# FFNs that open with gate and up together, two mixer-output panels taken bank by bank, and one group of sums moved behind a norm's factor

## The diff under test

Three edits. (1) `ada_sum(5)`, eight matmuls for modulation group 5, moves from before the sums of norm 1 to behind that norm's factor, writes to bank 0 instead of bank 6, and two short filler matmuls become one; the wait of the up product for `mod5_ready` goes. (2) Both FFNs open with `gate_up_first`: for each chunk of h, gate and up product together (in FFN 1 the chunk's sums of squares too, now in bank 2). (3) The last two mixer-2 output panels are merged: both panels for one bank, then for the next; VectorE's last weight splits ahead of FFN 1 are partly moved before the last y is scaled, partly behind the additions to x.

```diff
-        NSUM3, NRM3 = ps[0][:, 0:2], ps[1][:, 0:SEQ]
+        NSUM3, NRM3 = ps[2][:, 0:2], ps[3][:, 0:SEQ]
...
# ScalarE
-            split.ahead(nth("wout", 3))
+            split.ahead(nth("wout", 4))
             y_high(3)
-            for n in range(4, KC):
-                split.ahead(nth("wout", n))
+            split.ahead(nth("wout", KC - 1))
...
# VectorE
-            modulate(5, tell="mod5_ready")
+            modulate(5)
...
             y_inverse(3)
-            split.ahead(nth("wout", 3))
+            split.ahead(nth("wout", 4))
             y_scaled(3)
             y_low(3)
-            for n in range(4, KC):
-                split.ahead(nth("wout", n))
+            split.ahead(nth("wout", 5))
...
             low3(KC - 2)
             low3(KC - 1)
+            split.ahead(nth("wout", KC - 1))
             ffn(1)
...
# TensorE
-            ada_sum(5)
             sums(1)
             keep_awake(ps[4], 1)
             factor(1)
-            keep_awake(ps[4], 1)
+            ada_sum(5)
...
+                def gate_up_first():
+                    for what in "gu":
+                        await_split(m0 + f_pos(what, 0))
+                    for n, k in enumerate(X_ORDER if f == 1 else range(KC)):
+                        pe.wait_ge(s("h_lo"), 8 + 16 * f + n + 1)
+                        for what, bank in (("g", bank_of(f, 0)), ("u", UP[0])):
+                            hi, lo = hi_lo(m0 + f_pos(what, 0), k * P, P)
+                            T.matmul(bank[:, :], hi, h2[:, k, :, :].rearrange("p a b -> p (a b)"), start=(n == 0),
+                                     stop=False, skip_group_check=True)
+                            ins = T.matmul(bank[:, 0:SEQ], lo, h_hi[:, k, :], start=False, stop=(n == KC - 1),
+                                           skip_group_check=True)
+                            if n == KC - 1:
+                                ins.then_inc(panel_used, 1)
+                        if f == 1:
+                            sums3(n, k)
...
-                gate_up(0)
+                gate_up_first()
...
+            def wout_last():
+                for n in (KC - 2, KC - 1):
+                    await_split(nth("wout", n))
+                pe.wait_ge(s("y_lo"), KC)
+                for x in range(0, KC, 2):
+                    for n in (KC - 2, KC - 1):
+                        for c in X_ORDER[x:x + 2]:
+                            ins = product(ACC2[c // 2][:, SEQ * (c % 2):SEQ * (c % 2) + SEQ], hi_lo(nth("wout", n), c * P, P),
+                                          mxp(Y_ROWS[n]), False, n == KC - 1, shared=True)
+                        if x == KC - 2:
+                            ins.then_inc(panel_used, 1)
+                        elif n == KC - 1:
+                            line(ins, "wout_done")
...
-            for n in range(1, KC):
-                if n % 2 and n < 6:
+            for n in range(1, KC - 2):
+                if n % 2:
...
+            wout_last()
```

More of the change, by code:

```diff
@@ L379, in build, with mod_sums_of @@
         YSUM = ps[6][:, 128:136]
+        def mod_sums_of(g):
+            return ps[0][:, 0:KC + WIDE] if g == 5 else ps[6][:, KC * g:KC * g + KC + WIDE]
         NWIDE = ps[7][:, 0:SEQ].rearrange("p (t a) -> p t a", a=P)
@@ L1158, in modulate @@
                 dve.wait_ge(s("mod_sum"), g + n - 2)
-                line(V.tensor_tensor(mod[:, g:g + n, :].rearrange("p a b -> p (a b)"), MOD[:, 8 * g:8 * (g + n)],
+                line(V.tensor_tensor(mod[:, g:g + n, :].rearrange("p a b -> p (a b)"), mod_sums_of(g)[:, 0:KC * n],
                                      va[:, 8 * g:8 * (g + n)], add), tell)
@@ L1809, in ada_sum @@
                 for c in range(KC):
-                    ins = T.matmul(ps[6][:, KC * g + c:KC * g + c + WIDE], ada_acc(g)[:, c * P:(c + 1) * P], ones[:, 0:WIDE],
+                    ins = T.matmul(mod_sums_of(g)[:, c:c + WIDE], ada_acc(g)[:, c * P:(c + 1) * P], ones[:, 0:WIDE],
                                    start=True, stop=True)
@@ L2115, in gate_up @@
                             pe.wait_ge(s(freed_by), J - 1 + i * 2)
[L2116 to L2121, removed]
+                        for k in range(KC):
+                            if middle is not None and what == "g" and k == KC // 2:
                                 middle()
                             hi, lo = hi_lo(m, k * P, P)
-                            T.matmul(bank[:, :], hi, h2[:, k, :, :].rearrange("p a b -> p (a b)"), start=(n == 0),
+                            T.matmul(bank[:, :], hi, h2[:, k, :, :].rearrange("p a b -> p (a b)"), start=(k == 0),
                                      stop=False, skip_group_check=True)
-                            ins = T.matmul(bank[:, 0:SEQ], lo, h_hi[:, k, :], start=False, stop=(n == KC - 1),
+                            ins = T.matmul(bank[:, 0:SEQ], lo, h_hi[:, k, :], start=False, stop=(k == KC - 1),
                                            skip_group_check=True)
-                            if f == 1 and j == 0 and what == "u":
-                                sums3(n, k)
                         ins.then_inc(panel_used, 1)
@@ L2252, in wout_panel @@
                         pe.wait_ge(s(free_name(l)), freed[l][1])
-                for c in (X_ORDER if n == KC - 1 else range(KC)):
+                for c in range(KC):
                     if c == KC // 2 and middle is not None:
@@ L2256, in wout_panel @@
                     ins = product(ACC2[c // 2][:, SEQ * (c % 2):SEQ * (c % 2) + SEQ], hi_lo(m, c * P, P), mxp(k),
-                                  n == 0 and c % 2 == 0, n == KC - 1, shared=True)
-                    if n == KC - 1 and c % 2 and c != X_ORDER[-1]:
-                        line(ins, "wout_done")
+                                  n == 0 and c % 2 == 0, False, shared=True)
                 ins.then_inc(panel_used, 1)
+            def wout_last():
[11 more added lines that the diff above has]
+                            line(ins, "wout_done")
             pe.wait_ge(s("qk_ready"), 7)
```

## What the kernel has to compute

```python
# first block
mod = (silu(c) @ w_ada + b_ada)[:, None, :]          # six groups of 1024
sh1, sc1, gt1, sh2, sc2, gt2 = split(mod, 6)         # gt2 is group 5
x = x + gt1 * _hybrid_mixer(...)                     # ends in merged @ w_o
h = _rmsnorm(x, g_ffn) * (1.0 + sc2) + sh2           # norm 1
x = x + gt2 * ((silu(h @ w_gate) * (h @ w_up)) @ w_down)   # FFN 0, 22 feature steps
# second block
x = x + mixed @ w_out                                # mixer 2 output, 8 panels of 128 rows
gu = rms_norm(x, norm_ffn) @ w_gate_up               # norm 3, FFN 1
x = x + (silu(gu[..., :D_FF_2]) * gu[..., D_FF_2:]) @ w_down
```

## The kernel as it stood

| | us |
|---|---|
| median of three runs | 801.86 (801.17 to 805.5) |
| span of the profiled execution | 804.7 |
| TensorE busy (PE) | 756.7 (94%) |
| VectorE busy (DVE) | 556.2 (69%) |
| ScalarE busy (ACT) | 439.4 (55%) |
| share of PE in the chain that ended last | 83% |

### Its profile

One profiled execution on the slowest core, in us unless ns is written; L12 is line 12 of the kernel. 1 busy time (PEld: TensorE's weight loads), 2 busy tenths in 40 slices (PEclk: granted clock), 3 DMA queues, 4 the chain that ended last, 5 costly groups with the idle time before them and its releaser, 6 DMA issues.

```text
span 804.7 us, 14677 instructions
## 1 busy us (share of the span) xinstructions
PE 756.7 (94%) x5312; PEld 690.9 (86%) x5312; DVE 556.2 (69%) x1071; ACT 439.4 (55%) x831; POOL 62.7 (8%) x94
## 2 busy tenths in 40 slices
PE   3699999999999999999999999979899999999997
PEld 2599897899997999999999898767797999999997
DVE  3976449897996866666666856369774877777773
ACT  5337466666645655544554646477655654555552
POOL 7001011000445000000000020000000000000000
PEclk9799999999999999999999999899899999999999
DMA  9987797888895567656667294423153766666531
GB/s 294 333 218 240 190 224 219 275 273 267 256 308 150 149 193 201 189 167 198 182 189 161 55 260 125 119 79 92 41 156 100 212 176 195 180 188 192 170 102 53
DMA packets 186934, 148.24 MB, mean 184 GB/s; under 512 B 13663, under 2 KB 171297, under 8 KB 186873
## 3 DMA queue, kind: packets, MB, share of 16 engines
q1 hardware_dynamic: 183008, 143.61, 60.9%
q10 hardware_dynamic: 2232, 3.03, 2.0%
q0 software_dynamic: 1648, 1.00, 0.5%
HBM read 146.29 MB, written 1.36 MB: 183 GB/s over the span
## 4 chain that ended last, share of the span: by engine, by line
PE 83%; DVE 8%; ACT 5%; issue 2%; DMA 1%; ACTq 0%; POOL 0%; DVEq 0%; POOLq 0%
PE ps L2124 20%; PE ps L1762 14%; PE ps L1763 14%; PE ps L1764 14%; PE ps L2126 10%; DVE w_lo L1132 2%; ACT w_hi L692 1%; DMA arena<-in_x 1%; PE ps L2203 1%; PE ps L2006 1%; PE ps L1828 1%; PE ps L1810 1%; PE ps L2028 1%; PE ps L1993 1%; DVE sq L1273 1%
## 5 line engine op out<-in xcount | busy, mean ns | idle before, releaser
L1132 DVE TENSOR_TENSOR w_lo<-raw,w_hi 128x1024 fp32r<-128x1024 f32 (+3 forms) x223 | 270.8, 1236 | 83.5 <-ACT w_hi L692 82.2
L2124 PE MATMUL ps<-h,w_hi 128*128 128x512 f32 x704 | 255.3, 401 | 3.6 <-DVE h L1674 2.1
L692 ACT ACTIVATE w_hi<-raw 128x1024 fp32r<-128x1024 f32 (+3 forms) x223 | 226.4, 1039 | 23.2 <-PE ps L1764 7.9
L2126 PE MATMUL ps<-h,w_lo 128*128 128x256 f32 x704 | 199.7, 284 | 0.0
L2124 PEld LDWEIGHTS ps<-h,w_hi 128*128 128x128 f32 x704 | 133.3, 189 | 36.3 <-issue 1.8
L1762 PE MATMUL ps<-h,w_hi 128*128 128x256 f32 (+1 forms) x472 | 136.9, 290 | 5.4 <-ACT bias L1030 1.2
L2126 PEld LDWEIGHTS ps<-h,w_lo 128*128 128x128 f32 x704 | 133.4, 190 | 0.0
L1763 PE MATMUL ps<-h,w_hi 128*128 128x256 f32 (+1 forms) x472 | 133.0, 282 | 0.0
L1764 PE MATMUL ps<-h,w_lo 128*128 128x256 f32 (+1 forms) x472 | 132.9, 281 | 0.0
L1762 PE MATMUL ps<-g_hi,w_hi 128*128 128x256 f32 x352 | 98.6, 280 | 0.9 <-DVE g_lo L1464 0.9
L1762 PEld LDWEIGHTS ps<-h,w_hi 128*128 128x128 f32 (+1 forms) x472 | 89.4, 189 | 10.7 <-issue 6.8
(11 more groups left out here) (349 smaller groups left out, 1086.8 us busy)
## 6 DMA issues: line engine op xcount, KB each, us to landing
raw<-in_w_in SPq DMA_DIRECT2D x53, 512.0 KB, 5.1
raw<-in_w_down SPq DMA_DIRECT2D x44, 512.0 KB, 4.3
raw<-in_w_gate_up SPq DMA_DIRECT2D x44, 512.0 KB, 4.0
raw<-in_w_ada SPq DMA_DIRECT2D x32, 512.0 KB, 4.7
raw<-in_w_gate SPq DMA_DIRECT2D x22, 512.0 KB, 3.9
raw<-in_w_up SPq DMA_DIRECT2D x22, 512.0 KB, 4.9
raw<-in_w_ada SPq DMA_DIRECT2D x32, 256.0 KB, 5.8
raw<-in_w_o SPq DMA_DIRECT2D x8, 512.0 KB, 4.9
```

The lines of the kernel that those rows point to most:

```text
L692: A(w_hi[:, m % HL, 0:w], raw[:, n % RAW, 0:w], ACT.Copy).then_inc(hi_done, 1)
L1132: V.tensor_tensor(w_lo[:, m % HL, 0:w], raw[:, n % RAW, 0:w], w_hi[:, m % HL, 0:w].bitcast(f32), sub).then_inc(lo_done, 1)
L2124: T.matmul(bank[:, :], hi, h2[:, k, :, :].rearrange("p a b -> p (a b)"), start=(n == 0), stop=False, skip_group_check=True)
L2126: ins = T.matmul(bank[:, 0:SEQ], lo, h_hi[:, k, :], start=False, stop=(n == KC - 1), skip_group_check=True)
```

## Expected

The change acts at two serial seams between a residual sum and an FFN; elsewhere TensorE streams and keeps its length. Gains of 3.7 + 2.0 less 0 to 1.6, about 5 us net, gave 797.0 us, range 794.6 to 799.8.

## Timing with the edit

The edit hardly moved the run time (-0.47%).

| | before | changed |
|---|---|---|
| median of 19 runs, us | 801.58 | 798.85 |
| span of the profiled execution, us | 804.7 | 798.0 |
| ratio, with its 95% interval | | 0.9953 (0.9936 to 0.9971) |

What follows compares the result with a forecast made beforehand.

Steps and rivals of the forecast that it cites:

- the likeliest of the three outcomes: Whole kernel: faster by over 0.5% had chance 0.6, within 0.5% 0.36, slower 0.04.
- FFN 1's opening, 3.7 us: Mixer 2 to FFN 1: gate and up with sums end near 612.1 instead of 615.8, gaining 3.7 us.
- the three waits named for before: Mixer 2 to FFN 1, kernel before: TensorE idled 1.4 us, then 0.7 and 0.8.
- FFN 0, 2.0 us of 4.6 kept: Norm 1 to FFN 0: gate and up end 4.6 us earlier, but down(0) waits for g_lo(0); 2.0 us remain.
- The clock behind the new wait, 0 to 1.6 us: FFN 0's first down panel: a new wait of 2.6 us may bring half clock, costing 0 to 1.6 us.
- What the forecast rested this on: Kernel before: after 3 us idle at 524 the clock fell for about 3.3 us, worth 1.6 us.
- The strongest way to a slower kernel: Both FFN openings: late splits of second gate and up panel plus half clock stall more than gained, giving 806.5 us.

## Looking back

### Why the prediction was right about the gain and missed its size

The main cause of the measured gain is the seam between mixer 2 and FFN 1. From mixer 2's last y factor (four small matmuls, the last step before its final output panels) to the end of FFN 1's sums of squares it took 20.87 us before and takes 17.56 us now, 3.3 us less, in every trace with this side of the change. With that side alone the kernel took 799.09 us, a ratio of 0.9955, against 0.9953 for the whole change. Of the 3.3 us, 1.1 come from an earlier start (the first product of FFN 1 stands 8.31 us behind the y factor in place of 9.44), and 2.2 from an opening without waits (9.25 us in place of 11.43). The other side, norm 1 and the opening of FFN 0, shortens its seam by 1.9 us in every trace and by itself gained nothing: 804.55 us, a ratio of 1.0016.

- **Direction and range.** The forecast was 797.0 us with 794.6 to 799.8, and 0.6 for faster by over 0.5%. 798.85 us came, 0.47% by the ratio: inside the range, just short of that bound, so the likeliest of the three outcomes was not the one that came.
- **FFN 1's opening, 3.7 us.** The mechanism held: the merged panels end when the first chunks are ready, TensorE goes on without idling, and the opening needs 1.15 us a chunk. The end was put at 612.1 on the clock of before and came at 612.05. Mis-sized was what it is compared with: the trace of before had half clock in just this opening. In a second trace of before, at full clock, the seam took 20.87 us instead of 21.44. So the term is worth 3.3 us, and 3.9 only against an execution with half clock there. Of the three waits named for before, the first was 1.38 us as said; the other two were 0.42 and 0.32 us, not 0.7 and 0.8. They enter no sum.
- **FFN 0, 2.0 us of 4.6 kept.** Right. The down panel was forecast 2.0 us earlier and came 2.1 earlier, of which 0.2 lay ahead of the change. The reason held too: the low part of step 0's hidden values, which this panel needs, stands behind 4.35 us of operations of 0.16 us each on VectorE. With that chain moved behind it the wait went, and the down panel came another 1.91 us earlier. The wait was 1.8 us and not 2.6, since gate and up ended 0.8 us later than forecast on the clock of before: when the last chunk was ready, TensorE was only about to begin the chunk ahead of it, which took 0.7 us.
- **The clock behind the new wait, 0 to 1.6 us.** That the wait can bring half clock behind it was named, and it came: in one of three traces that had the wait empty the granted clock stood at 0.50 for some 3 us of the down panel, and the stretch lost 1.5 us. What it costs on average the runs bound only loosely. With the FFN 0 side alone the seam gained 1.9 us and the time rose by 1.3 (-0.7 to 3.4), so 3.2 us were lost, twice the most that was allowed for. With four filler matmuls in that wait, and the down panel starting no earlier, the ratio fell from 1.0016 to 0.9964, about 4 us, and the mean clock rose from 0.980 to 0.984. But in the changed kernel itself the two seams give 5.2 us and the gain is 3.8 (2.3 to 5.1), in a second run 4.4, so 0.8 to 1.4 are missing, within the forecast. And with VectorE's chain moved and no wait left, the ratio fell from 0.9953 to 0.9937, 1.3 us, where 1.9 of the seam and 4 of the wait would have been 5.9. A cost of 4 us in the changed kernel does not fit that. That the wait costs time is borne out by one pair of runs, on two chips; its size in the changed kernel stays open.
- **What the forecast rested this on** was misread: the idle time ahead of the half clock at 527 was 4.6 us, not 3. And it passed over half clock in the seam that it described: in all three traces of the old FFN 0 opening, behind 1.41 us of idle time and waits for one chunk after another, the clock stood at 0.50 for some 3 us. It cost little there, since TensorE was waiting for chunks 0.79 us apart: in the first trace the last chunk was ready at 261.51 and taken at 261.81. The change takes this stretch away, which raises the mean clock and hardly the speed.
- **The strongest way to a slower kernel**, late splits of the second gate and up panels that stall the openings, did not come: from the end of FFN 1's sums to its first down panel it took 7.04 us before and 7.05 now, and in FFN 0 TensorE went through step 1's gate and up without a wait.

The two profiled executions stand 6.7 us apart, and only part of that is the change: 1.9 us came at FFN 0, 3.9 at FFN 1 (0.6 of it half clock in before), 0.8 in norm 2 and mixer 2, where traces with and without the change vary alike, and 0.2 ahead of the change; the rest is -0.1.

The Trainium skill, page "TensorE: Matmul & The Clock Gate", section "Part 1: The HAM clock gate", says that a monitor of how busy the engine recently was switches its clock between 1.2 and 2.4 GHz, and that this monitor runs freely instead of starting with the kernel. The traces agree with the first: every low stretch here is at 0.50. The second would fit that the same wait of 1.8 us met half clock in one trace and full clock in two; the monitor itself no run here shows.

Open: which stretches of half clock the slower timed executions had, as only the profiled ones have a trace; in the eight traces mixer 2 varied most, 142.73 to 148.51 us, with three to seven such stretches in it. Open too are why the filled wait gained more than the 1.5 us of one stretch, and how the 3.3 us at FFN 1 divide among the merged panels, the moved splits and the opening.

### What to carry to other kernels

Before moving a product earlier, look up who delivers the operand behind the next one: a chain of tiny operations on another engine turned 4 us of earlier products into 1.9 us and a wait. Count such a wait twice, as idle time and as a chance of half clock behind it; moving what holds it gave 1.9 us in the trace, filling it may help. Where executions of one kernel differ by some microseconds, compare stretches between fixed events in several traces, and note the granted clock in each, before a gain is read off the difference of two spans.

### What the runs showed of the hardware

- Half clock behind a wait of 1.8 us is a matter of the execution: one trace in three had it. Twelve executions of one program, the changed kernel, ranged from 794.22 us at a mean clock of 0.988 to 804.57 us at 0.976.
- Behind 1.41 us of idle time and matmuls that then wait for each chunk, the clock fell to 0.50 in three traces of three; where matmuls filled that gap and two products took each chunk, in none of five.
- With four matmuls whose product nobody reads, 1.89 us of TensorE's time in a wait, the ratio to the kernel before was 0.9964, against 1.0016 without them on another chip.
- With the operands ready, a chunk of gate and up products, 2x(512 + 256) columns, took 0.71 us at full clock; with the sums of squares between them 1.15 us.
